# Row index of the second expert from one-hot products on TensorE, slot transfers after its gather, six weight chunks issued ahead of the slot table's reload

## The diff under test

Four things. VectorE builds a second set of one-hot rows (`second`) for the second expert, and four small TensorE products with the token numbers give its row index directly; VectorE copies it to `icur`. GpSimd clears `xg` and issues the gather of the second expert's rows as soon as that index is there, and only then the 16 slot transfers, which stood ahead of it before (the first four could begin when the first 128 tokens were assigned). The sync engine issues chunks 6 and 7 of expert 0, the bias of expert 1 and chunks 0 to 3 of expert 1 ahead of its wait for the slot transfers. ScalarE converts chunk 1 of expert 1 after the silu of expert 0 and the high part of the second rows, not before them.

```diff
@@ sync engine
             def weights(j, ahead=0):
                 if not isinstance(j, int):
                     bias_parts(j * NE, 0)
-                for k in range(ahead, UP):
-                    gate_up(j, 0, k - UP, 0, k)
-                with sp.Fori(0, NE - 1) as e:
+                    for k in range(UP):
+                        gate_up(j, 0, k - UP, 0, k)
+                if ahead:
+                    for k in range(ahead, UP):
+                        gate_up(j, 0, k, 1, k)
+                    for r in range(DN):
+                        down(j, 0, UP + r, 0, r)
+                with sp.Fori(1 if ahead else 0, NE - 1) as e:
...
             sp.dma_start(prow[:, :, :], ...).then_inc(p_loaded, 16)
+            for k in range(RING, UP):
+                gate_up(0, 0, k - UP, 0, k)
+            bias_parts(1, 1)
+            for k in range(4):
+                gate_up(0, 0, k, 1, k)
             sp.wait_ge(scattered, 16 * CH * TOPK)
             sp.dma_start(slots[0:ROWS, :, :].rearrange("p e f -> p (e f)"), slot_rows[0]).then_inc(slots_loaded, 16)
             sp.wait_ge(x1_stored, 16 * CH)
             sp.wait_ge(rows_stored, 16 * CH)
-            weights(0, RING)
+            weights(0, 4)
@@ GpSimd
             pool.wait_ge(filled, 16 * PASSES + 16)
+            pool.wait_ge(rows_stored, 16 * CH)
+            step(g.memset(xg[:, :], 0.0))
+            pool.wait_ge(idx_done, 1)
+            fetch()
             for c in range(CH):
                 send(c)
-            pool.wait_ge(rows_stored, 16 * CH)
-            step(g.memset(xg[:, :], 0.0))
             one_pass(0)
@@ GpSimd, one_pass
                 else:
                     gather(m0, slots[0:ROWS, 0:1, 0], k0 + 1)
-                pool.wait_ge(et_done, t0 + 1)
-                gather(m0 + 1, slots[0:ROWS, 1:2, 0], k0 + 2)
+                    pool.wait_ge(et_done, t0 + 1)
+                    gather(m0 + 1, slots[0:ROWS, 1:2, 0], k0 + 2)
@@ ScalarE, one_pass
                 for i in range(n_high, UP + 2):
-                    if i == UP + 1:
+                    if i == UP:
                         a.activation(spare[:, 0:1], ones[:, 0:1], ACT.Silu)
-                    high(j, 0, i - UP)
+                    if i < UP + 1:
+                        high(j, 0, i - UP)
                 gate(j, 0, -1, n0)
                 turned_high(t0 + 1, xgT_h)
+                high(j, 0, 1)
@@ VectorE, assign
+                step(v.scalar_tensor_tensor(at_next[:, :], rk_ps[c % 2][:, 1:2], 1.0, chosen[:, c, 1:2], ALU.add, ALU.mult))
+                v.tensor_scalar(second[c][:, :], tokrow[:, 1:ROWS + 1], at_next[:, 0:1], None, ALU.is_equal
+                                ).then_inc(first_chosen, 1)
@@ VectorE
+            def second_index():
+                dve.wait_ge(first_mm, 2)
+                v.tensor_copy(icur[:, :], ix_ps[0:ROWS, :]).then_inc(idx_done, 1)
...
                     low(j, 0, -UP)
+                    second_index()
                     first_rows(range(4))
@@ TensorE
             first_rows((1, 2), range(4, KD))
+            pe.wait_ge(first_chosen, 2 * CH)
+            pe.wait_ge(route_done, 1)
+            for c in range(CH):
+                o = t.matmul(ix_ps[0:ROWS, :], second[c][:, :], tokid[:, c:c + 1], start=c == 0, stop=c == CH - 1)
+            o.then_inc(first_mm, 1)
             first_rows((CH - 1,), range(4, KD)).then_inc(first_mm, 1)
```

More of the change, by code:

```diff
@@ L335, in program @@
         first = [here(f"first{i}", [P, P], F32) for i in (2, 3)]
+        second = [here(f"second{i}", [P, ROWS], F32) for i in range(CH)]
+        tokid = here("tokid", [P, CH], F32)
+        at_next = here("at_next", [P, 1], F32)
         assert top[0] <= (nc.sbuf_usable_end - CH * DM * 4) // 64 * 64
@@ L415, in program @@
         lg_ps, rk_ps, cn_ps = [bank[4], bank[6]], [bank[5], bank[7]], bank[6]
+        ix_ps = bank[6][:, NE:NE + 1]
         last_ps = gu_ps[:, DM:]
@@ L821, in _, with fetch @@
                         o.then_inc(win_sum, 1)
[L824 to L831, removed]
+            def fetch():
                 g.indirect_dma_start(out=xg[:, :], out_offset=None, in_=h_rows,
@@ L835, in gather @@
                                      ).then_inc(xg_loaded, 16)
+            def gather(m, col, steps):
+                pool.wait_ge(xg_loaded, 16 * m - 16)
+                alone(pool)
+                g.tensor_copy(icur[:, :], col).then_inc(idx_done, 1)
+                pool.wait_ge(idx_done, steps)
+                alone(pool)
+                fetch()
             def send(c):
@@ L1204, in first_rows @@
             def first_rows(ks):
-                act.wait_ge(first_mm, ks[0] // 4 + 1)
+                act.wait_ge(first_mm, ks[0] // 2 + 1)
                 for k in ks:
@@ L1676, in shares @@
                 step(v.tensor_reduce(share[:, c, :], oh[c % 2][:, :, :].rearrange("p k e -> p e k"), AX.X, ALU.add))
+            step(v.tensor_copy(tokid[:, :], routed[:, :, 0, 0]))
             for c in range(CH - 1):
@@ L2119, in _ @@
             first_rows((0,), range(4, KD))
-            pe.wait_ge(first_chosen, CH)
+            pe.wait_ge(first_chosen, 2 * CH - 1)
             first_rows((CH - 1,), range(4)).then_inc(first_mm, 1)
             first_rows((1, 2), range(4, KD))
+            pe.wait_ge(first_chosen, 2 * CH)
[3 more added lines that the diff above has]
+            o.then_inc(first_mm, 1)
             first_rows((CH - 1,), range(4, KD)).then_inc(first_mm, 1)
@@ L2240, in one_pass @@
                 if isinstance(j, int):
-                    pe.wait_ge(first_mm, 2)
+                    pe.wait_ge(first_mm, 3)
                     pe.sem_inc(et_done, 1)
```

## The computation

```python
logits = (hf @ w_router + b_router).astype(jnp.float32)
top_val, top_idx = lax.top_k(logits, TOP_K)
weights = jax.nn.softmax(top_val, axis=-1)
...
xb = hf[tok]                                   # the rows of one expert
gu = xb @ w_gate_up[e] + b_gate_up[e]
gate, up = jnp.split(gu, 2, axis=-1)
gate = jnp.minimum(gate, SWIGLU_LIMIT)
up = jnp.clip(up, -SWIGLU_LIMIT, SWIGLU_LIMIT)
act = (up + 1.0) * gate * jax.nn.sigmoid(SWIGLU_ALPHA * gate)
return act @ w_down[e] + b_down[e]
...
out = jnp.zeros((n_tok, d), jnp.float32).at[row_token].add(y_rows)
```

## Baseline

| | before |
|---|---|
| median of 3 (us) | 1826.7 (1823.47 to 1828.57) |
| profiled execution, its own time (us) | 1828.02 |
| its span in the profile (us) | 1826.3 |
| TensorE busy | 1789.8 us, 98% |
| VectorE busy | 1410.4 us, 77% |
| ScalarE busy | 1180.0 us, 65% |
| GpSimd busy | 634.8 us, 35% |
| share of the chain that ended last | PE 85%, GpSimd 4%, DVE 4%, issue 3%, ACT 3%, DMA 1% |
| DMA while experts run | 366 to 389 GB/s in whole slices |

### Profiler output for the unedited kernel

How to read it: one execution, slowest core, us unless ns; L and a number is a source line. 1 busy time by engine, 2 the same in 40 slices (tenths; PEclk the granted TensorE clock), 3 DMA queues, 4 the chain that set the end, 5 groups by cost and what they waited for, 6 DMA issues and landing times.

```text
span 1826.3 us, 25525 instructions
## 1 busy us (share of the span) xinstructions
PE 1789.8 (98%) x8997; PEld 1482.9 (81%) x8997; DVE 1410.4 (77%) x1028; ACT 1180.0 (65%) x937; POOL 634.8 (35%) x326
## 2 busy tenths in 40 slices
PE   7999999999999989999999999999999999999998
PEld 6888888677889978888888888888888888888886
DVE  4576676563334679999989989989999999999984
ACT  5655465342222567777777777777777777777775
POOL 5223324430000313543543453453353354354110
PEclk9999999999999999999999999999999999999999
DMA  6434443333338289999999999999999999999961
GB/s 188 135 95 104 116 127 99 111 125 92 93 104 300 82 328 371 380 366 383 378 368 381 383 372 384 384 374 376 389 373 374 386 376 373 388 376 365 386 218 47
DMA packets 151817, 504.51 MB, mean 276 GB/s; under 512 B 13706, under 2 KB 74258, under 8 KB 118132
## 3 DMA queue, kind: packets, MB, share of 16 engines
q1 hardware_dynamic: 141652, 478.49, 70.5%
q0 software_dynamic: 10064, 25.23, 5.9%
q10 hardware_dynamic: 48, 0.07, 0.0%
HBM read 489.60 MB, written 22.25 MB: 280 GB/s over the span
## 4 chain that ended last, share of the span: by engine, by line
PE 85%; POOL 4%; DVE 4%; issue 3%; ACT 3%; DMA 1%; SPq 0%; DVEq 0%; POOLq 0%; ACTq 0%
PE gu_ps L2144 25%; PE dn_ps L2159 12%; PE gu_ps L2148 12%; PE gu_ps L1904 7%; PE gu_ps L1906 7%; PE gu_ps L1905 7%; PE dn_ps L2165 6%; PE et_ps L2130 2%; PE gu_ps L2310 1%; PE dn_ps L2310 1%; PE gu_ps L1926 1%; ACT w_hi L921 1%; POOL win L816 1%; POOL dx L802 1%; POOL slot_rows L841 1%
## 5 line engine op out<-in xcount | busy, mean ns | idle before, releaser
L1718 DVE TENSOR_TENSOR split_l<-ring,split_h 128x2048 fp32r<-128x2048 f32 x384 | 868.0, 2286 | 91.8 <-ACT split_h L1189 88.0
L1189 ACT ACTIVATE split_h<-ring 128x2048 fp32r<-128x2048 f32 x384 | 730.0, 1915 | 150.8 <-PE gu_ps L2148 115.2
L2144 PE MATMUL gu_ps<-split_h,xgT_h 128*128 128x512 f32 x992 | 273.7, 398 | 1.7 <-DVE xgT_l L1724 1.7
L2144 PE MATMUL gu_ps<-split_h,xgT_l 128*128 128x512 f32 x992 | 266.8, 391 | 0.0
L2148 PE MATMUL gu_ps<-split_l,xgT_h 128*128 128x512 f32 x992 | 266.7, 391 | 0.0
L829 POOL COPY icur<-slots 96x1 int32 (+1 forms) x31 | 59.1, 1905 | 536.3 <-PE et_ps L2130 536.3
L832 POOL DMA_INDIRECT xg<-h_rows,icur x31 | 225.1, 7261 | 27.2 <-POOL icur L829 27.2
L2148 PEld LDWEIGHTS gu_ps<-split_l,xgT_h 128*128 128x128 f32 x992 | 186.8, 188 | 40.1
L2144 PEld LDWEIGHTS gu_ps<-split_h,xgT_l 128*128 128x128 f32 x992 | 186.7, 188 | 40.1
L2144 PEld LDWEIGHTS gu_ps<-split_h,xgT_h 128*128 128x128 f32 x992 | 182.2, 189 | 43.7 <-issue 8.7
L1372 DVE TENSOR_TENSOR w_lo<-w_raw,w_hi 128x2048 fp32r<-128x2048 f32 (+1 forms) x45 | 103.9, 2309 | 139.2 <-ACT w_hi L921 132.9
(11 more groups left out here) (358 smaller groups left out, 2764.1 us busy)
## 6 DMA issues: line engine op xcount, KB each, us to landing
ring<-in_w_gate_up SPq DMA_DIRECT2D x256, 1024.0 KB, 7.6
ring<-in_w_down SPq DMA_DIRECT2D x128, 1024.0 KB, 8.7
w_raw<-in_w_in SPq DMA_DIRECT2D x28, 1024.0 KB, 5.9
arow<-acum_rows POOLq DMA_DIRECT2D x16, 512.0 KB, 6.4
w_raw<-in_w_ssd_out SPq DMA_DIRECT2D x8, 1024.0 KB, 5.8
w_raw<-in_w_in SPq DMA_DIRECT2D x9, 512.0 KB, 6.5
w_raw<-in_w_mix_out SPq DMA_DIRECT2D x4, 1024.0 KB, 8.7
wpg<-in_w_ple_gate SPq DMA_DIRECT2D x2, 2048.0 KB, 19.0
```

Source lines behind the costliest of these rows:

```text
L1189: a.activation(split_h[s % SPLIT][:, :], ring[s % RING][:, :], ACT.Copy).then_inc(hi_done, 1)
L1718: v.tensor_tensor(split_l[s % SPLIT][:, :], ring[s % RING][:, :], split_h[s % SPLIT][:, :].bitcast(F32), ALU.subtract).then_inc(lo_done, 1)
L2144: t.matmul(gu_ps[:, b * 512:b * 512 + 512], x[:, k, :], split_h[s][:, b * 512:b * 512 + 512], start=False, stop=False)
```

## Forecast, written ahead of the run

TensorE bounds the expert layer, so only its gaps count. Chunk 4 of expert 1 6.5 us later, 4 us gain already used up, plus one to two for the clock: 1826.7 + 8 = 1834.7 us; predicted 1834.5, likely 1822 to 1842.

## Timing with the edit

Run time went up by 0.54%.

| | before | after |
|---|---|---|
| median (us) | 1826.1 (1823.45 to 1828.57, 5 runs) | 1835.78 (1834.84 to 1836.22, 5 runs) |
| ratio after/before | | 1.0054, 95% interval 1.0044 to 1.0065 |
| profiled execution, its own time (us) | 1828.02 | 1835.7 |
| its span in the profile (us) | 1826.3 | 1833.9 |
| TensorE busy (us) | 1789.8 | 1789.8 |

The change made the kernel 0.54% slower. The medians differ by 9.7 us, the two profiled executions by 7.7 us (their spans by 7.6 us): the one of before took 1828.02 us, 1.9 us more than the median of its kernel.

A forecast was written before the change was run, and what follows sets the result against it.

The forecast's parts named there:

- one to two for the clock: TensorE at expert 1: the clock falls after an idle stretch, adding one to two us.
- the term for chunk 4: Chunk 4 of expert 1 begins 6.5 us later than its 678.51 us before, the 4 us gain already used up.
- The first product of expert 1 near 660.5 us: TensorE: with chunks and rows early, expert 1 starts near 660.5 us, not 664.28, gaining 4 us.
- The dependent work of about 3.4 us behind expert 0: Between experts 0 and 1: silu, high part and low part take about 3.4 us after expert 0 ends near 657.
- The transfers hold up behind VectorE: GpSimd's 16 slot transfers, beside VectorE's subtractions: about eleven issued by 670 us, last issued near 676, landed near 679.
- The rule used: A GpSimd issue in a row of subtractions waits until VectorE lets go: four or five transfers by 656 us.
- Chunk 4 at about 685 us: Sync engine's queue: chunk 4 of expert 1 stands behind the transfers; load, high part and start bring it to about 685 us.
- The way to the other side: Transfers slip through VectorE's short gaps at 1.3 to 2 us, land by about 665; 4 to 5 us gain stays: 1822 us.

## Review

### Why the prediction was right

The main cause of the measured outcome: the sync engine's in-order queue held weight chunk 4 of the second expert (expert 1) behind its wait for the 16 slot transfers, and these, moved behind the gather and beside VectorE's 2.29 us subtractions, ran until 675 us. TensorE stopped 9.37 us. Putting the transfers back ahead of the gather took 8.8 us off (1826.96 against 1835.78 us); leaving their place and cutting the subtractions of nine chunks to 64 columns took 10.0 us off (1825.74 us); letting all eight gate-up chunks pass the wait took 6.9 us off (1828.9 us), and the stop then stood, shorter, at the next chunk behind the wait. So the stop comes from late transfers and from what stands behind the wait in the queue, together.

Point by point:

- **Forecast 1834.5 us, slower; measured 1835.78 us.** The sum took chunk 4's start 6.5 us later than before and added one to two for the clock, 8 us in all. In the profiled executions the parts were 4.9 us at chunk 4, 1.6 us of low clock right behind the stop, and 1.1 us of small waits on a drained ring, which the forecast did not have: 7.6 us. The medians differ by 9.7 us. That the total came so close is in part luck: the term for chunk 4 was 1.6 us too large, and the small waits were missing.
- **The first product of expert 1 near 660.5 us, from 664.28.** Too early: it ran at 662.15 us, a gain of 2.1 us and not 4. The dependent work of about 3.4 us behind expert 0 was right (3.36 us), but expert 0 ended at 658.8 us and not near 657: before, it had ended at 657.7 us, and the forecast left out the added work in front of it. VectorE's extra operations put the one-hot products 1.1 us later (624.64 against 623.52 us), the index products took 0.76 us on TensorE, and expert 0 began 1.8 us later (636.73 against 634.91 us). 0.8 us of that came back, since chunks 6 and 7 no longer made TensorE pause.
- **The gain at chunk 2.** Before, TensorE stopped three times between 657.7 and 664.3 us and then ran at a low clock (0.50 on average from 664 to 668 us): the first twelve products of expert 1 took 5.29 us. In the changed kernel there was one stop of 1.49 us, the clock stayed full, and they took 2.85 us, so at chunk 2 of expert 1 it was 4.65 us ahead (668.33 against 672.98 us). This gain does not enter the sum, which goes by the time of chunk 4: the 9.37 us stop used it up, as forecast.
- **The transfers hold up behind VectorE.** Right in kind. The rule used, that an issue waits until the whole row of subtractions is over, failed in a row of five, where one transfer got through per subtraction, at 1.90 us plus 0.30 us, and seven were out by 656 us, not four or five. It held in the row of two from 665.93 us: the transfer issued at 666.03 us took 5.23 us, through both subtractions, and ended 0.85 us after them. What makes the difference is not shown. With both, twelve were out by 670 us (eleven forecast), and the last was issued from 674.1 to 675.1 us (forecast 676).
- **Chunk 4 at about 685 us.** Measured 683.43 us, 4.9 us behind the kernel before. The last transfer landed at 676.24 us (forecast 679); from there load, high part and start took 7.2 us, where the forecast had about 6.
- **The way to the other side**, transfers slipping through at 1.3 to 2 us each and a gain of 4 to 5 us kept, did not happen with the full subtractions. With them shortened the transfers ran at 1.27 us each (0.97 plus 0.30) and the stop went, but the median was 1825.74 us against 1825.45 for the kernel before, no gain that can be measured. In its profiled execution the lead at chunk 2 of expert 1 was 1.95 us and not 4.65: the whole execution stood 1.0 us later already at 608 us, and a low clock in the first products of expert 1 took 1.6 us.

The Trainium skill, in "SBUF — State Buffer", section "SBUF: two separate sides", says that a transfer issued from GpSimd has its descriptors written by that engine's own cores, and that they are locked out while VectorE holds the shared pair of ports. The trace agrees on the effect: 0.97 us in a gap, 1.90 to 3.1 us beside a subtraction, 5.23 us beside two. The same section names operations in a two-port mode for this trap, and two-input operations only against a GpSimd operation that reads SBUF; here the operation is a float32 subtraction with two SBUF inputs, and cutting it to 64 columns, which brought the transfers down to 0.97 us each, shows that it is this subtraction that holds them up. No run here shows which port is held.

What stays open: the medians differ by 9.7 us and the profiled executions by 7.7 us. The profiled execution of the kernel before was 1.9 us longer than its median; where those 1.9 us lie is not shown, as no profile of one of its faster executions was compared. It is also not shown why the clock fell in some executions and not in others.

### What to carry to other kernels

When work is moved behind something else on one engine, ask who waits for its last piece in an in-order queue, and what stands behind that wait: here 16 tiny transfers of about 1 us each held back 1 MB chunks that had nothing to do with them. Count a GpSimd-issued transfer by the price it has beside the VectorE operation that will run there (here 2.2 us each in a row of five subtractions, and once 5.5 us with the pause behind it), not by its price in the quiet stretch it is moved out of (1.27 us). And parts of one change can depend on each other: the early chunks and ScalarE's new order alone, without the one-hot index, cost 7.0 us (1832.48 against 1825.45 us), because the gather's table then waits behind them.

### What the runs showed of the hardware

- In a gapless row of subtractions on VectorE (five in 11.18 us, 2.24 us each), GpSimd issued one small indirect transfer per subtraction (1.90 + 0.30 us). In a row of two (4.48 us) one such transfer took 5.23 us, through both; the kernel with eight chunks issued ahead shows the same 5.23 us. With the subtractions at 64 columns a transfer took 0.97 us. The issue of a gather of 96 rows of 4 KB took 7.68 us beside three subtractions, and 1.01 us when VectorE was idle (at 679 us in the changed kernel).
- A load of 24 KB took 1.6 us from issue to landing in the kernel before, with a near-empty DMA queue. Issued right behind 1 MB chunks in flight it took 6.5 us (the early chunks alone) and 7.9 us (the slot transfers put back in front).
- The idle time right before does not tell alone whether TensorE's clock falls. At the one-hot products the granted clock stayed at 1.00 after 1.65 us of idle in the changed kernel; after 1.93 us at the same place, with the slot transfers put back in front, it averaged 0.53 from 630 to 636 us, and expert 0 began 4.5 us later. At the start of expert 1 it stayed at 1.00 after 1.49 us in the changed kernel and averaged 0.57 from 664 to 668 us after 1.48 us with the short subtractions. An average near 0.5 is the lower of its two levels, 1.2 GHz in place of 2.4.
